# Reciprocal square roots in eight VectorE instructions instead of eleven, in a three-layer transformer on one core

### Which function is being tuned?

```python
def rmsnorm(x, g):
    xf = x.astype(jnp.float32)
    y = xf * lax.rsqrt(jnp.mean(xf * xf, axis=-1, keepdims=True) + EPS)
    return (y * g.astype(jnp.float32)).astype(x.dtype)
...
qa = rope(rmsnorm(qa.reshape(B, S, 2 * A_HEADS, HEAD_DIM), gq_a), cos, sin)      # the same for ka, qb, kb
...
q = rmsnorm((h @ wq).reshape(B, S, X_HEADS, X_HEAD_DIM), gq)                      # cross attention, two layers
k = rmsnorm(k.reshape(B, -1, X_HEADS, X_HEAD_DIM), gk)
...
h = h * lax.rsqrt(jnp.mean(h * h, axis=-1, keepdims=True) + NORM_EPS)             # mLSTM, per head
...
h2 = rms_norm(x, norm2_g[l]) * (1.0 + scale2) + shift2                            # before the router
x = x + gate2 * expert_choice_ffn(h2, w_router[l], b_router[l], w_gate[l], w_up[l], w_down[l])
```

### Which lines change?

`rsqrt` computes the same function with a third-order step and one Newton step behind the guess. The guess takes one instruction instead of two: the multiplication by -0.5 on the integer bits replaces the shift and the negation. So that the third-order step needs no further constant, all callers give the mean times 64/9 (`ROOT`), which is folded into the constants of an instruction that they have anyway. A call has eight dependent instructions instead of eleven. The shapes, the callers and their order stay as they are.

```diff
+ROOT = 64.0 / 9.0
...
 def rsqrt(g, y, mean, tmp):
 
     v = g.nc.vector
-    guess = y.bitcast(I32)
-    g.vlink(v.tensor_scalar(guess, mean.bitcast(I32), 1, None, ALU.logical_shift_right))
-    g.vlink(v.tensor_scalar(guess, guess, -1.0, float(0x5F3759DF), ALU.mult, ALU.add))
-    for _ in range(3):
-        g.vlink(v.tensor_tensor(tmp, y, y, ALU.mult))
-        g.vlink(v.scalar_tensor_tensor(tmp, tmp, -0.5, mean, ALU.mult, ALU.mult))
-        g.vlink(v.scalar_tensor_tensor(y, tmp, 1.5, y, ALU.add, ALU.mult))
+    g.vlink(v.tensor_scalar(y.bitcast(I32), mean.bitcast(I32), -0.5, float(0x5F3759DF), ALU.mult, ALU.add))
+    g.vlink(v.tensor_tensor(tmp, y, y, ALU.mult))
+    g.vlink(v.tensor_tensor(tmp, tmp, mean, ALU.mult))
+    g.vlink(v.scalar_tensor_tensor(tmp, tmp, -10.0 / 3.0, tmp, ALU.add, ALU.mult))
+    g.vlink(v.scalar_tensor_tensor(y, tmp, 5.0, y, ALU.add, ALU.mult))
+    g.vlink(v.tensor_tensor(tmp, y, y, ALU.mult))
+    g.vlink(v.scalar_tensor_tensor(tmp, tmp, -0.5 / ROOT, mean, ALU.mult, ALU.mult))
+    g.vlink(v.scalar_tensor_tensor(y, tmp, 1.5, y, ALU.add, ALU.mult))
...
-    g.vlink(v.tensor_scalar(mean, total, 1.0 / D, EPS, ALU.mult, ALU.add))
+    g.vlink(v.tensor_scalar(mean, total, ROOT / D, ROOT * EPS, ALU.mult, ALU.add))
     rsqrt(g, g.rstd, mean, tmp)
...
```

More of the change, by code:

```diff
@@ L668, in row_scale @@
                 dve.wait_ge(*s_squared.at(apart))
-                g.vlink(v_.tensor_scalar(mean, total, 1.0 / P, EPS, ALU.mult, ALU.add))
+                g.vlink(v_.tensor_scalar(mean, total, ROOT / P, ROOT * EPS, ALU.mult, ALU.add))
                 rsqrt(g, rstd, mean, total)
@@ L991, in _ @@
             dve.wait_ge(*mem_squared.at(1))
-            g.vlink(v.tensor_scalar(mst[:, 1, :], mst[:, 0, :], 1.0 / D, EPS, ALU.mult, ALU.add))
+            g.vlink(v.tensor_scalar(mst[:, 1, :], mst[:, 0, :], ROOT / D, ROOT * EPS, ALU.mult, ALU.add))
             rsqrt(g, mem_rstd, mst[:, 1, :], mst[:, 3, :])
@@ L1036, in _ @@
             g.vlink(v.tensor_reduce(total, key_square.rearrange("p (h d) -> p h d", d=P), AX.X, ALU.add))
-            g.vlink(v.tensor_scalar(mean, total, 1.0 / P, EPS, ALU.mult, ALU.add))
+            g.vlink(v.tensor_scalar(mean, total, ROOT / P, ROOT * EPS, ALU.mult, ALU.add))
             rsqrt(g, rstd, mean, tmp)
@@ L1248, in scales @@
                 dve.wait_ge(*summed.at(h + 1))
-                ins = nc.vector.scalar_tensor_tensor(mean[:, h, :], g.psum[:, 7, 4 * h:4 * h + 4], 1.0 / P, g.rstd2,
+                ins = nc.vector.scalar_tensor_tensor(mean[:, h, :], g.psum[:, 7, 4 * h:4 * h + 4], ROOT / P, g.rstd2,
                                                      ALU.mult, ALU.mult)
@@ L1252, in scales @@
                 dve.wait_ge(*sums_read.at(h + 1))
-                g.vlink(nc.vector.tensor_scalar(mean[:, h, :], mean[:, h, :], EPS, None, ALU.add))
+                g.vlink(nc.vector.tensor_scalar(mean[:, h, :], mean[:, h, :], ROOT * EPS, None, ALU.add))
                 rsqrt(g, rq[:, h, :], mean[:, h, :], tmp[:, h, :])
@@ L1724, in head_norm @@
             dve.wait_ge(*reduced.at(("kb", "qa", "ka", "qb").index(name) + 1))
-            g.vlink(v.tensor_scalar(mean, total, 1.0 / 64, EPS, ALU.mult, ALU.add))
+            g.vlink(v.tensor_scalar(mean, total, ROOT / 64, ROOT * EPS, ALU.mult, ALU.add))
             rsqrt(g, rstd, mean, tmp)
@@ L1736, in _ @@
         g.vlink(v.tensor_reduce(total[:, 4:8], ksq, AX.X, ALU.add))
-        g.vlink(v.tensor_scalar(mean[:, 0:4], total[:, 0:4], 1.0 / 256, EPS, ALU.mult, ALU.add))
-        g.vlink(v.tensor_scalar(mean[:, 4:8], total[:, 4:8], 1.0 / 64, EPS, ALU.mult, ALU.add))
+        g.vlink(v.tensor_scalar(mean[:, 0:4], total[:, 0:4], ROOT / 256, ROOT * EPS, ALU.mult, ALU.add))
+        g.vlink(v.tensor_scalar(mean[:, 4:8], total[:, 4:8], ROOT / 64, ROOT * EPS, ALU.mult, ALU.add))
         rsqrt(g, rstd, mean, tmp)
@@ L2340, in norm @@
             two = slice(t, t + 2)
-            g.vlink(v.tensor_scalar(mean[:, two], total[:, two], 1.0 / D, EPS, ALU.mult, ALU.add))
+            g.vlink(v.tensor_scalar(mean[:, two], total[:, two], ROOT / D, ROOT * EPS, ALU.mult, ALU.add))
             rsqrt(g, rstd[:, two], mean[:, two], tmp[:, two])
@@ L2753, in head_scale @@
             dve.wait_ge(*h_read.at(h + 1))
-            g.vlink(v.tensor_scalar(hst[:, 1, :], hst[:, 0, :], 1.0 / P, EPS, ALU.mult, ALU.add))
+            g.vlink(v.tensor_scalar(hst[:, 1, :], hst[:, 0, :], ROOT / P, ROOT * EPS, ALU.mult, ALU.add))
             rsqrt(g, hst[:, 2, :], hst[:, 1, :], hst[:, 3, :])
@@ L3100, in row_scale @@
             g.vlink(v.tensor_tensor(mean[:, c], lo_sums[:, c], hi_sums[:, c], ALU.add))
-            g.vlink(v.tensor_scalar(mean[:, c], mean[:, c], 1.0 / D, EPS, ALU.mult, ALU.add))
+            g.vlink(v.tensor_scalar(mean[:, c], mean[:, c], ROOT / D, ROOT * EPS, ALU.mult, ALU.add))
             rsqrt(g, g.rstd[:, c], mean[:, c], scratch[:, c])
```

### What did one profiled run look like?

The page is one execution under the profiler, slowest core; times in us unless marked ns, Lnnn a source line. Parts: engine busy times, 40 slices in busy tenths (PEclk is TensorE's granted clock), DMA queues, the critical chain, the costliest instruction groups (busy, mean ns, idle before and its releaser), DMA issues. The chain is left out here.

```text
span 2819.9 us, 26894 instructions
## 1 busy us (share of the span) xinstructions
PE 2660.3 (94%) x10597; PEld 1431.0 (51%) x10597; DVE 1228.2 (44%) x2500; ACT 481.3 (17%) x1061; POOL 76.6 (3%) x173
## 2 busy tenths in 40 slices
PE   8998999999999999999999998979998989988888
PEld 4545645887446845888444444544332323323233
DVE  2398864435566764775665436551111111101111
ACT  2123623221001113222001222520000000000000
POOL 0000000000000000210000201000000000000000
PEclk9999999999999999999999999989999999999999
DMA  8131022123443322674444112238999999999999
GB/s 301 45 119 60 1 90 89 60 90 113 169 165 123 120 90 71 220 238 158 149 168 160 61 53 89 86 125 365 430 431 431 429 433 430 431 430 429 432 432 373
DMA packets 87375, 612.87 MB, mean 217 GB/s; under 512 B 11306, under 2 KB 13116, under 8 KB 65388
## 3 DMA queue, kind: packets, MB, share of 16 engines
q1 hardware_dynamic: 76832, 580.85, 51.2%
q0 software_dynamic: 9072, 29.43, 3.1%
q10 hardware_dynamic: 1372, 1.25, 0.1%
HBM read 609.37 MB, written 6.32 MB: 218 GB/s over the span
## 5 line engine op out<-in xcount | busy, mean ns | idle before, releaser
L3343 PE MATMUL banks<-ring,second_arena 128*64 128x512 f32 x944 | 213.9, 607 | 37.2 <-DMA ring<-in_w_gate 22.2
L1391 PE MATMUL banks<-hT,ring 128*128 128x256 f32 x1024 | 224.4, 379 | 0.5 <-issue 0.5
L1391 PEld LDWEIGHTS banks<-hT,ring 128*128 128x128 f32 x1024 | 194.4, 190 | 27.3 <-DVE hT L231 1.0
L312 PE MATMUL banks<-ring,second_arena 128*128 128x512 f32 x448 | 193.3, 592 | 0.0
L3343 PE MATMUL banks<-second_arena 128*64 128x512 f32 x736 | 164.5, 596 | 17.1 <-DMA second_arena<-in_w_gate 17.1
L312 PE MATMUL banks<-ring,x_sums 128*128 128x512 f32 x384 | 169.9, 592 | 0.0
L3343 PEld LDWEIGHTS banks<-ring,second_arena 128*64 128x64 f32 x944 | 67.9, 139 | 177.5 <-issue 129.9
L3539 DVE TENSOR_TENSOR x_rows<-banks,x_rows 128x512 f32<-128x512 f32 x56 | 38.7, 691 | 265.8 <-PE banks L3402 265.8
L312 PEld LDWEIGHTS banks<-ring,second_arena 128*128 128x128 f32 x448 | 84.8, 190 | 104.8 <-issue 104.0
L3343 PE MATMUL banks<-ring,mod 128*64 128x512 f32 x512 | 119.9, 624 | 16.7 <-DMA ring<-in_w_down 16.7
L3570 DVE TENSOR_TENSOR mod<-banks,mod 128x512 f32<-128x512 f32 x32 | 22.1, 691 | 234.9 <-PE banks L3343 229.1
(11 more groups left out here) (659 smaller groups left out, 3895.5 us busy)
## 6 DMA issues: line engine op xcount, KB each, us to landing
ring<-in_w_down SPq DMA_DIRECT2D x40, 2048.0 KB, 7.7
ring<-in_w_gate SPq DMA_DIRECT2D x14, 4096.0 KB, 31.6
ring<-in_w_up SPq DMA_DIRECT2D x14, 4096.0 KB, 31.8
second_arena<-in_w_gate SPq DMA_DIRECT2D x14, 4096.0 KB, 27.3
ring<-in_w_down SPq DMA_DIRECT2D x12, 4096.0 KB, 31.8
ring<-in_w_up SPq DMA_DIRECT2D x20, 2048.0 KB, 7.6
second_arena<-in_w_up SPq DMA_DIRECT2D x16, 2048.0 KB, 28.6
hT<-in_w_up SPq DMA_DIRECT2D x16, 2048.0 KB, 29.9
```

The source lines that it names most:

```text
L312: mm = self.g.nc.tensor.matmul(bank, a[:, k, :], b[:, k, :], start=(j % self.per == 0 and k == 0), stop=(j % self.per == self.per - 1 and ...
L1391: mm = nc.tensor.matmul(g.psum[:, bank_of[name], i * half:i * half + half], weights[:, k, i * P:i * P + P], rows[:, k, :], start=(k == 0), ...
L3343: mm = nc.tensor.matmul(g.psum[64 * e:64 * e + 64, bank, :], lhs(q * half + k)[:, 64 * e:64 * e + 64], w[e][k], start=first, stop=last)
```

### How long did it take before?

| | |
|---|---|
| time, median of 3 runs | 2820.33 us (2819.8 to 2822.97) |
| profiled execution, its own time | 2821.69 us |
| its span | 2819.9 us |
| PE busy | 2660.3 us (94%) |
| DVE busy | 1228.2 us (44%), 2500 instructions |
| ACT busy | 481.3 us (17%) |
| HBM | 609.37 MB read, 218 GB/s over the span |

### What was expected?

The prediction took TensorE to bound the kernel up to about 1900 us and the weight stream behind that. Shorter waits summed to 8.7 us, some of it lost, giving 2812 us, in a range from 2807 to 2818 us.

### What happened to the run time?

The edit saved 0.56% of the run time.

The changed kernel takes 2805.23 us (2804.26 to 2806.47), the kernel before 2821.64 us over the runs beside it (2819.8 to 2822.97). The ratio is 0.9944, with a 95% interval of 0.9933 to 0.9954: 16.4 us less, outside the predicted range on the fast side. The span of the profiled execution went from 2819.9 to 2803.2 us, 16.7 us less.

What follows compares the result with a forecast made beforehand.

Steps and rivals of the forecast that it cites:

- Only calls ahead of a wait of TensorE count.: A shorter `rsqrt` pays only where TensorE waits for a VectorE chain with a call; most of 34 calls give nothing.
- A round of three instructions costs 0.68 us on 32 columns and 0.58 us on few.: Three dependent instructions removed per call: 0.68 us on 32 columns, 0.58 us on one; at most about 20 us over 34 calls.
- The waits shrink by 8.7 us in all.: Sum of the savings forecast at TensorE's waits in first mixer, cross attentions, mLSTM and router: 8.7 us.
- Heads of the first mixer: First layer's mixer: four calls of 32 columns one behind the other, TensorE waiting 2.8 us at their end; 2.7 us saved.
- cross attention: In each cross attention, two calls ahead of the 2.5 us wait for the normalised probabilities; 2.3 us saved.
- mLSTM: Waits of 3.5, 3.8 and 1.6 us with one, two and one calls ahead: 0.7 + 1.3 + 0.6 us saved.
- router: The router's last call stands in the chain that starts the experts; 0.6 us saved.
- last mLSTM head: A last head of the mLSTM may give 0.5 us.
- Some of it is lost, so the time is 2812 us.: No wait gives more than it has, and another operand may arrive last, so some is lost; 2812 us predicted.
- may leave it at its full clock: TensorE is slow after these waits; a shorter wait may leave it at its full clock; no size given.
- Time won before 1902 us reaches the end.: The experts' weight stream stands idle until their first matmuls free slots, so time won before 1902 us should reach the end.
- The slower outcome that was feared: Earlier start shifts weight transfers against slot-freeing matmuls; a pair of experts loses a few microseconds; about 2826 us, chance of slower 0.04.

### Why was the prediction right about the path and wrong about the size?

The main cause of the measured 16.4 us is that shorter VectorE chains let TensorE wait less: in the two traces nine waits shrank by 9.1 us in all. About 7 us more come from TensorE's clock, which at five places was at its full level (2.4 GHz) where it had been at the lower one (1.2 GHz) before. With three dummy instructions put back into every call the gain was gone (2820.19 us); with the 23 calls ahead of a wait of TensorE short and the others long it was all there (2804.1 us).

Of the clock's part, 4.7 us lie right behind three of the shortened waits, and 2.4 us at two places whose own waits did not change. That the low clock behind the three waits came from standing idle is shown: with these waits of the old kernel filled by useless transposes, the work behind them ran at full clock and the time fell from 2820.64 to 2816.41 us. That a shorter wait by itself keeps the clock up is not shown: with only the 23 calls short, two of the three places were slow behind waits as short as in the changed kernel, and other places were faster instead.

*Only calls ahead of a wait of TensorE count.* Right: the 11 other calls, shortened alone, gave 2821.16 us against 2821.22 us.

*A round of three instructions costs 0.68 us on 32 columns and 0.58 us on few.* Right: a call of 32 columns fell from 2.47 to 1.80 us, one of a single column from 2.12 to 1.55 us. The Trainium skill (VectorE: DVE Perf Modes, "Rules for kernel authors") says of chained operations that their number is what to reduce; the trace agrees, with 0.19 to 0.23 us from one start to the next for each of them, whichever operation it is.

*The waits shrink by 8.7 us in all.* Right in size: the nine waits gave 9.1 us by the traces. Heads of the first mixer 2.7 forecast and 3.0 measured, cross attention 2.3 and 2.4, mLSTM 2.6 and 2.6 in the same three waits, router 0.6 and 0.6. The "last mLSTM head" for 0.5 us gave nothing, since its wait is for ScalarE (2.4 us in both kernels); the head before it gave 0.6 us.

*Some of it is lost, so the time is 2812 us.* Here it failed. The prediction saw that TensorE is slow after these waits and that a shorter wait "may leave it at its full clock", but left this without a price, and set the likeliest time by the waits alone. The missing term is about 7 us. Three parts of it lie behind shortened waits: 16 transposes of the first mixer went from 3.55 to 1.97 us (1.3 us of it reach the next step), 16 matmuls of the mLSTM from 8.71 to 7.03 us, its scores from 5.40 to 3.70 us. The other two do not: the start of the second layer's mixer gave 1.6 us, and the experts' first 32 matmuls went from 6.24 to 5.45 us. No run tested these two by themselves. The price of the first place could have been read beforehand, since the trace before has the same 16 transposes at full clock at 252.68 us, in 1.91 us; which places would change level could not be read from it. What is left of the 16.7 us of span, about 0.5 us, is small gains and losses, among them 0.8 us from the first two transfers that TensorE waits for, which landed earlier.

*Time won before 1902 us reaches the end.* Right: the experts' second group of matmuls starts 16.64 us earlier than before, and the group that starts at 2811.02 us before starts at 2794.27 us after, 16.75 us earlier. The weight stream, which bounds the last third, moved as a whole. The slower outcome that was feared, a shift of the transfers against the matmuls that costs microseconds at the end, did not come.

### What carries over to other kernels?

When a wait of TensorE gets shorter, price two things: the wait itself, and the stretch behind it that the trace shows at the lower clock against the same instructions at the full one. The second is a chance and not a sum to count on, since the place may stay slow and another change level instead. An instruction taken out of a dependent chain is worth the time from its start to the next one's (here about 0.2 us) only where another engine waits for the chain; the calls nobody waits for gave nothing. Where a chain can't be shortened, useless work on TensorE during the wait can win the clock's part alone: here 4.2 us with three waits filled.

### What did the runs show of the hardware that was not expected?

The clock can also fall or stay with the same work and the same gaps around it. At the start of the second layer's mixer the waits are alike in both kernels, yet over 4 us of its matmuls TensorE was at 0.58 of its clock before and at 1.00 after. Timeline of TensorE, before and after:

```profile
877.93 1.09 PE L421 MATMUL banks<-ident,x_rows 128*128 128x128 f32 x8 [0.85 <-DVE x_rows L395]
880.36 4.88 PE L1931 MATMUL banks<-hT,ring 128*128 128x256 f32 x14 [1.34 <-issue]
```

```profile
872.62 1.09 PE L423 MATMUL banks<-ident,x_rows 128*128 128x128 f32 x8 [0.84 <-DVE x_rows L397]
875.05 4.12 PE L1933 MATMUL banks<-hT,ring 128*128 128x256 f32 x18 [1.34 <-issue]
```

Here 14 matmuls take 4.88 us and then 18 take 4.12 us. From these transposes to the first matmul that reads `o_tokens` it took 11.0 to 11.1 us in the kernel before and in the four runs that reached the place up to 1.8 us earlier, and 9.4 us in the changed kernel and in the run with only the 23 calls short, which reached it 5.3 to 5.4 us earlier. But the changed kernel with its waits filled reached it 6.3 us earlier and took 10.9 us again. So reaching it earlier does not by itself bring the full clock, and the cause stays open.

So the clock's part is a sum over places that come and go. In the run in which only the 23 calls ahead of a wait of TensorE were short, the mLSTM's 16 matmuls and its scores were slow again, behind waits as short as in the changed kernel, in its timeline of TensorE:

```profile
1598.45 1.16 PE L2548 MATMUL banks<-second_arena 128*128 128x128 f32 x8 [2.78 <-DVE second_arena L2707]
1599.45 8.73 PE L2531 MATMUL banks<-hT,ring 128*128 128x512 f32 x16
...
1702.12 5.29 PE L2603 MATMUL banks<-second_arena 128*128 128x512 f32 x8 [2.52 <-DVE second_arena L2732]
```

It was faster elsewhere, by 2.7 us in the second cross attention and 3.3 us around 1330 us, and its time was 1.1 us below that of the changed kernel. Waits of 2.5 and 2.8 us were thus followed by either level: the scores took 5.29 us here and 3.70 us in the changed kernel, the 16 matmuls 8.73 and 7.03 us.
